# Moving one eighth of an output projection on TensorE's program, from before the turning of a normed tile to behind that tile's first query

### Which function is being tuned?

```python
h = h + even_layer(h, ...)            # jnp.concatenate([att, conv], axis=-1) @ w_out
h = h + peer_ffn(h, ...)
# peer_ffn, for each row:
q = (hb @ w_query)                                   # hb = rms_norm(h): 1024 -> 2048
s = jnp.einsum('thpc,phkc->thpk', q, keys)           # scores against 2 x 128 keys for 8 heads
sv, si = lax.top_k(s, 16)                            # then the 16 best sums of the 16 x 16 pairs
idx, gate = ...                                      # 128 experts of 16384 a row, softmax of 16 per head
act = gelu(einsum('tnd,td->tn', expert_u[idx], hb))
out = einsum('tn,tnd->td', gate * act, expert_v[idx])
```

### What does the change do?

On PE the call `project_tensor(pe, 4)`, the projection of the first 512 columns of tile 1, moves from its place behind `meta_rows_tensor` to behind `first_query(0)`, the first quarter of tile 0's queries. No other instruction list changes: ACT, DVE, POOL and SP issue the same instructions in the same order.

```diff
--- before.py
+++ after.py
@@ -2176,7 +2176,6 @@
             meta_scores_tensor(pe)
             project_tensor(pe, 3)
             meta_rows_tensor(pe)
-            project_tensor(pe, 4)
             start_tensor(pe, 1, P, 0)
             pe.wait_ge(s_routed, 2)
             meta_select_tensor(pe, top_i, META_IDX, s_midx)
@@ -2191,6 +2190,7 @@
                 pe.wait_ge(s_read, first_piece(1) + s)
                 scores_tensor(pe, first_piece(1) + s, s, P)
             first_query(0)
+            project_tensor(pe, 4)
             pe.wait_ge(s_idx, 1)
             pe.wait_ge(s_mgate, 1)
             first_query(1)
```

### What did one profiled run look like?

One profiled execution on the slowest core, in us unless ns is written; L12 is line 12 of the kernel. 1 busy time (PEld: TensorE's weight loads), 2 busy tenths in 40 slices (PEclk: granted clock), 3 DMA queues, 4 the chain that ended last, 5 costly groups with the idle time before them and its releaser, 6 DMA issues. The chain is left out here.

```text
span 3008.6 us, 41796 instructions
## 1 busy us (share of the span) xinstructions
PE 1886.5 (63%) x13334; PEld 770.7 (26%) x13334; DVE 1857.9 (62%) x4621; ACT 809.5 (27%) x3257; POOL 1363.8 (45%) x2651
## 2 busy tenths in 40 slices
PE   9999976755664575455665566566655666444444
PEld 4774322221222122122222222221222222111111
DVE  2153767885686567565776567755776577644444
ACT  2033122223222222123223332232222322232223
POOL 0000235555555555355555554554555555555554
PEclk9999987877877686777787787777877777666666
DMA  5131699999999999999999999999999999999998
GB/s 191 64 133 57 248 348 418 421 420 420 417 415 421 418 419 420 416 402 421 420 415 420 417 414 421 419 409 421 417 420 408 421 420 414 419 421 420 420 420 335
DMA packets 165497, 1140.20 MB, mean 379 GB/s; under 512 B 18672, under 2 KB 19696, under 8 KB 29856
## 3 DMA queue, kind: packets, MB, share of 16 engines
q0 software_dynamic: 149760, 1090.59, 88.0%
q1 hardware_dynamic: 15520, 46.94, 4.1%
HBM read 1135.30 MB, written 2.10 MB: 378 GB/s over the span
## 5 line engine op out<-in xcount | busy, mean ns | idle before, releaser
L1887 DVE SCALAR_TENSOR_TENSOR ring_early<-ring_early,psum 128x1024 f32<-128x1024 f32 x704 | 857.8, 1218 | 612.8 <-DMA ring_early<-in_peer_uv,idx_u 293.6
L1721 PE MATMUL psum<-ring_early,w_col 128*32 128x256 f32 x5504 | 541.2, 499 | 716.3 <-ACT w_col L1787 630.1
L1887 DVE SCALAR_TENSOR_TENSOR ring_late<-ring_late,psum 128x1024 f32<-128x1024 f32 x336 | 409.4, 1218 | 307.1 <-DMA ring_late<-in_peer_uv,idx_u 156.6
L1596 POOL DMA_INDIRECT ring_early<-in_peer_vu,idx_u x352 | 343.5, 976 | 451.6 <-DVE ring_early L1887 155.1
L1596 POOL DMA_INDIRECT ring_early<-in_peer_uv,idx_u x352 | 342.8, 974 | 410.2 <-PE psum L1721 163.4
L1721 PE MATMUL psum<-ring_late,w_col 128*32 128x256 f32 x2688 | 272.0, 501 | 367.0 <-ACT w_col L1787 334.8
L1721 PEld LDWEIGHTS psum<-ring_early,w_col 128*32 128x32 f32 x5504 | 192.7, 133 | 1101.5 <-issue 755.3
L1779 ACT ACTIVATE ge<-ga 128x4 f32<-128x4 f32 (+2 forms) x256 | 52.6, 206 | 1407.2 <-POOL ga L1845 1407.2
L1787 ACT ACTIVATE w_col<-block_fold,weight 128x32 f32<-128x32 f32 x1024 | 268.9, 313 | 419.0 <-POOL weight L1861 393.6
L1230 PE MATMUL psum<-wq,hbT 128*128 128x512 f32 x512 | 313.5, 701 | 0.8 <-ACT hbT L1163 0.8
L1596 POOL DMA_INDIRECT ring_late<-in_peer_vu,idx_u x168 | 161.3, 960 | 262.7 <-PE psum L1721 148.8
(11 more groups left out here) (273 smaller groups left out, 2225.3 us busy)
## 6 DMA issues: line engine op xcount, KB each, us to landing
wq<-in_peer_w_query SPq DMA_DIRECT2D x16, 1024.0 KB, 18.5
w_ring<-in_even_w_in SPq DMA_DIRECT2D x5, 2048.0 KB, 8.0
ring_early<-in_peer_vu,idx_u POOLq DMA_INDIRECT x352
ring_early<-in_peer_uv,idx_u POOLq DMA_INDIRECT x352
w_ring<-in_even_w_out SPq DMA_DIRECT2D x1, 4096.0 KB, 14.4
ring_late<-in_peer_vu,idx_u POOLq DMA_INDIRECT x168
ring_late<-in_peer_uv,idx_u POOLq DMA_INDIRECT x168
hT<-in_x_T SPq DMA_DIRECT2D x4, 528.0 KB, 6.9
```

The source lines that it names most:

```text
L1596: nc.gpsimd.indirect_dma_start(pair_cells(at), None, uv_rows if at.side else vu_rows, bass.IndirectOffsetOnAxis(idx_u[par][:, i:i + 1], 0) ...
L1721: nc.tensor.matmul(block_part(b, n), w_col[:, i % W_SLOTS, :], v_cell(at)[:, part_cols(n)], start=False, stop=last, skip_group_check=True) ...
L1887: nc.vector.scalar_tensor_tensor(out=cell, in0=cell, scalar=1.0, in1=rows, op0=ALU.mult, op1=ALU.mult, accum_out=dot[par][:, i:i + 1]).the ...
```

### What were the times without the change?

| what | value |
|---|---|
| time, median of 3 runs | 3009.4 us (3008.2 to 3010.8) |
| time of the profiled execution | 3010.31 us |
| its span in the trace | 3008.6 us |
| PE busy | 1886.5 us (63%) |
| DVE busy | 1857.9 us (62%) |
| POOL busy | 1363.8 us (45%) |
| ACT busy | 809.5 us (27%) |
| fetched by POOL's gathers | 1090.59 MB |
| mean rate over the span | 379 GB/s |

### What did the forecast say?

Expert-row fetching by DMA bounds the long stretch, PE's list up to piece 5 the start; −0.8 (query) + 2.0 (clock) + 7.8 (piece) = +9.0 us on 3009.4 gives 3018.4 us, range 3013.5 to 3021.5 for 8 in 10 runs.

### Faster or slower?

About level: a run takes 0.34% more time than it did.

The changed kernel takes 3020.1 us (median of 8 runs, 3018.3 to 3023.2) against 3010.6 us for the one before in the same comparison (3008.0 to 3013.7). The ratio is 1.0034, with a 95% interval of 1.0025 to 1.0044: slower by 0.34%, a small change but clear of the interval; 9.5 us between the medians. The profiled execution took 3019.3 us with a span of 3017.5.

A forecast was written before the change was run, and what follows sets the result against it.

The forecast's parts named there:

- The path: At the start, PE's list up to piece 5 is the critical path, over 7 us later than the dots need.
- −0.8 us for the earlier query: First query on PE, held then only by the selection, could start at 311.91: gain 0.81 us.
- +2.0 us for the clock: Low clock after PE's new gap costs selection and first query 1.6 to 2.4 us, taken as 2.0.
- The upper bound of 3.3 us for the whole restart: Most work lost to low clock after PE's gap; all on the path gives +10.3 us, 3019.7.
- Which gap: PE would stand from 301.9 to 308.4 and again from about 310.3 to 311.4, at a cost in clock.
- The transposes: Between PE's two gaps: they run at full clock in dense work; whether they help regain it was left open.
- +7.8 us for the piece: Behind first_query(0) on PE the piece fills no gap and adds its 7.83 us.
- lower bound of 7.0: Delay of piece 5's copy and all that hangs on it without a clock loss: +7.0 us, 3016.4.
- Carried to the end: From ge on, engines run fixed lists that depend on each other, so the whole +9.0 us reaches the end.
- Rival 1: DMA engines' spare 17 us between 344 and 432 us takes up the delay; if half, 3013.9. Chance 0.09.
- Rival 2: First query's scores and DVE's first sort decide the start: 3008.6 to 3010.6. Chance 0.03, plus 0.02 for an unseen path.
- Rival 3's worse form: Slow clock on PE lasts into the second query: 2 us more, 3021.7. Chance 0.10.

The follow-up runs named there:

- e4: Kernel before with piece 5's copy behind the first four weight columns and its last three matmuls between the first sums; 3005.9 us, ratio 0.9986.
- e1: Changed kernel with unread matmuls filling both PE gaps, six ahead of the transposes and two behind them; 3017.5 us against 3010.2, ratio 1.0022.
- e6: Changed kernel with piece 5 also cut and its last three matmuls between the first sums; 3016.0 us, ratio to before 1.0018.
- e2: Changed kernel with the moved piece cut to its first matmul in its new place; 3012.2 us, ratio to before 1.0006.
- e3: Kernel before with the same piece cut to its first matmul in its old place; 3011.4 us, ratio 1.0005.
- e8: Changed kernel with only the first gap filled, six unread matmuls ahead of the transposes; first sum 10.1 us later than before.
- e10: Second run of the same kernel as e8; first sum 9.58 us later than before.
- e7: Changed kernel with only the second gap filled, two unread matmuls between transposes and selection; first sum 0.44 us earlier than in the changed kernel.
- e11: Second run of the same kernel as e7; 3024.1 us, 13.9 us over before.
- e5: Kernel before with piece 5 cut as in e4 and piece 4 spread into PE's waits; 3005.0 us, ratio 0.9982.
- e9: Second run of the same kernel as e5; granted clock 0.76 from 303.2 to 309 us.

### Why was the prediction right?

**The path.** The chain PE to piece 5, ACT's copy, ge, first sum, ninth gather was read off. e4 confirms it: taking piece 5 out of it gave 3.9 us at the first sum and 4.3 in the time. One reading in it was too large: PE's list was said to be over 7 us later than the dots would need. In e4 ge came 7.3 us earlier and the first sum only 3.9, since DVE writes the weight behind ge no sooner.

**−0.8 us for the earlier query.** It was 0.90 in e1 at full clock (311.38 − 301.52 = 9.86 after the addition, before 10.76), and 0.51 in after, where the selection ran at the low clock. Right in size.

**+2.0 us for the clock: the term that was mis-sized.** In after the transposes lost 0.93 us (1.97 against the 1.04 of the earlier trace rows; 1.97 is also the row at 471.71 in the earlier trace rows), hidden as forecast; the selection lost 0.35 and the query 2.35 behind it, 2.7 in place of 1.6 to 2.4. The upper bound of 3.3 us for the whole restart is passed in after itself (0.93 + 0.35 + 2.35 = 3.6) and more so in e6, where 0.93 + 0.35 + 3.0 make 4.3. The query's records took 9.48, 8.49, 10.11, 9.60, 10.00 and 9.48 us in the six runs with the second gap unfilled (after, e2, e6, e3, e8, e10). After, e2 and e6 have the same PE list up to there and lost 2.35, 1.4 and 3.0 us in it. So the sum came out in its range, but its middle value for this term could have been off by over 1 us either way.

**Which gap.** I took the first, longer gap for the cause. That is so in after and e7, where the granted clock is 0.50 already under the transposes (1.97 and 1.94 us). But e8 and e10 show that it isn't needed: with the first gap filled and the transposes at 1.09 us, the query behind a stand of 1.91 us still took 10.00 and 9.48 us. Only with both filled (e1) is all of it at a clock of 1.00.

**The transposes.** Whether they help the clock to come back, the forecast left open. The runs speak both ways. For their not counting: in e8 the last ordinary matmul ends at 306.05 and the next begins at 310.13, and without the transposes between them that is one gap of 4.1 us; and in after the 2.7 us lost behind the transposes are by themselves as much as the 2.5 to 3.3 us that the forecast read off for a whole restart. Against it: in e7 and e11 the query was at full clock (7.11 us), where e7's expectation had 9 us or more for that case. In e11 the granted clock is 0.50 from 307 to 309, 0.74 from 309 to 312.4 and 1.00 from there. That puts its return (an estimate from these windows) at about 310.8, some 1.2 us after the first ordinary matmul behind the transposes, while in after it came back some 5.7 us after it. Nothing settles it, since no run replaces the transposes by ordinary matmuls.

**+7.8 us for the piece.** 7.73 in after; e1, without a clock loss, has a first sum 6.80 us later, 0.2 under the lower bound of 7.0 given. e2 takes eight of its nine matmuls away and gets their 6.9 us back. With the terms as measured the sum is −0.9 + 2.7 + 7.7 = +9.5 us (measured: 9.57) against the +9.0 forecast.

**Carried to the end.** Ninth gather +9.57, memset +10.55, time +9.5. Rival 1, which gave 17 us of spare in the DMA engines between 344 and 432 us, falls: the stretch from the first sum to the memset took 89.6 us in after and 88.6 in before, so nothing was taken up in it, nor in any other profile with a late start; and behind the memset all agree within 1.3 us. The spare in the engines didn't help here, where the gathers wait for dots and sums: for the ninth POOL stood 16.82 us on PE in after, 9.10 in before. Rival 2 falls by e4 and e6. Rival 3's worse form, a low clock into the second query, didn't come: the second query took 7.03 us.

The forecast of 3018.4 us stands against 3020.1 in a comparison where before was itself 1.2 us higher than in the runs shown, so the shift was +9.0 against +9.5. That the profiled execution took 3019.3 us, as forecast to the tenth, is luck: it reached the changed place 1.3 us earlier than before's, which by chance made up for 0.6 us more at the first sum and 1.0 us more from there to the memset.

### What carries over to other kernels?

A piece of work that fitted into a wait cost almost nothing (here at most 0.9 of 7.8 us), and moved behind it cost all its time (7.73 us in after): look at what the engine, which keeps the order of its list, would do instead before calling a place early or late (in after PE stood 6.40 us for hb, and the piece, whose wait for s_mix was over at 301.31, came at 323.49). The cheap test is to cut the piece down where it stands; when that wins nothing, it was in a gap. On TensorE the filled gap also kept the clock: the query's records took 7.11 us with both gaps filled (e1), and 9.60 us with eight of the piece's nine matmuls left out of the gap (e3), against 7.13 in before. And in this kernel, whose long stretch is bound by transfers (DMA share 1.01 at 416 GB/s), what its start lost or gained counted in full; the way to gain there was to take off the critical chain what the first results don't need (piece 5: −4.3 us).

### What did the runs show of the hardware that I had not expected?

- A gap of 1.9 us behind eight transposes was enough for the granted clock to go from 1.00 to 0.50 (e8, e10). The query of eight 512-column matmuls behind it lost 2.4 to 2.9 us (9.48 and 10.00 against 7.13).
- How much is lost after the same gaps varies from run to run: 1.4 to 3.0 us in the query behind the same instructions (e2, after, e6).
- The clock was low for some microseconds inside dense work after a wait of 0.77 us (e5, e9: 0.74 and 0.76 over 5.8 us), while before and e4 show it at 1.00 there. No run explains it.
- 2577 us of transfer-bound work repeated to within 1.3 us over thirteen profiles of ten different programs. The 90 us ahead of it varied by 7 us (88.0 to 95.1), and the time at which DVE's second meta addition starts by 2.2 us (300.56 to 302.71).
